# Order of the value and key projections, precision of the cross attention and loading of the feed-forward weights in a decoder layer

**Trace summary.** How to read it: one execution, slowest core, us unless ns; L and a number is a source line. 1 busy time by engine, 2 the same in 40 slices (tenths; PEclk the granted TensorE clock), 3 DMA queues, 4 the chain that set the end, 5 groups by cost and what they waited for, 6 DMA issues and landing times.

```text
span 423.8 us, 5033 instructions; the slowest of 8 cores (416.3 to 423.8 us)
## 1 busy us (share of the span) xinstructions
PE 394.4 (93%) x1862; PEld 327.6 (77%) x1862; DVE 252.9 (60%) x319; ACT 231.0 (55%) x402; POOL 154.8 (37%) x178
## 2 busy tenths in 40 slices
PE   8797979999999999999999999998696997999976
PEld 8575868888778889898888888896574776887765
DVE  3699615333898464629000033938699999878662
ACT  3887256424675366658011164767845665678550
POOL 4853002201463052335200030344436655555580
PEclk9999999999999999999999999999979799899989
DMA  6993554233030110134000053089999279999911
GB/s 138 348 321 111 128 175 145 76 120 128 2 100 4 47 47 6 51 67 180 2 0 2 0 169 130 2 247 297 344 312 329 108 259 298 326 273 378 301 50 51
DMA packets 18889, 64.31 MB, mean 152 GB/s; under 512 B 2224, under 2 KB 2224, under 8 KB 17328
## 3 DMA queue, kind: packets, MB, share of 16 engines
q1 hardware_dynamic: 18864, 63.98, 47.0%
HBM read 63.45 MB, written 0.52 MB: 151 GB/s over the span
## 4 chain that ended last, share of the span: by engine, by line
PE 61%; DVE 19%; DMA 10%; ACT 5%; issue 4%; SPq 1%; ACTq 0%
PE ps L337 48%; PE ps L507 4%; PE ps L604 4%; DVE w_l_S L321 4%; DMA w_raw_V<-in_w 3%; PE ps L584 3%; DMA mem_nat<-in_memn 3%; DVE x_l L1312 3%; DVE dn_l L977 2%; DMA wo_raw<-in_wout 2%; DMA wk_raw<-in_wkv 2%; DVE w_l_hB L321 1%; DVE w_l_V L321 1%; DVE sq_acc L998 1%; DVE w_l_hA L321 1%
## 5 line engine op out<-in xcount | busy, mean ns | idle before, releaser
L337 PE MATMUL ps<-x_h,wk_h 128*128 128x512 f32 x128 | 52.3, 408 | 2.9 <-DVE x_l L1312 2.0
L337 PE MATMUL ps<-w_h_S,x_h 128*128 128x512 f32 x128 | 49.9, 390 | 1.4 <-DVE k_f L407 1.4
L337 PE MATMUL ps<-x_h,wk_l 128*128 128x512 f32 x128 | 50.0, 391 | 0.0
L337 PE MATMUL ps<-x_l,wk_h 128*128 128x512 f32 x128 | 49.9, 390 | 0.0
L529 DVE SCALAR_TENSOR_TENSOR sp_f<-ps,sp_f 128x320 f32<-128x320 f32 (+2 forms) x24 | 13.0, 557 | 61.8 <-ACT sp_f L524 61.8
L337 PE MATMUL ps<-w_l_S,x_h 128*128 128x512 f32 x128 | 49.8, 389 | 0.0
L337 PE MATMUL ps<-w_h_S,x_l 128*128 128x512 f32 x128 | 49.8, 389 | 0.0
L977 POOL TENSOR_TENSOR dn_l<-dn_raw,dn_h 128x1024 fp32r<-128x1024 f32 x11 | 29.5, 2683 | 41.5 <-ACT dn_h L970 34.4
L414 ACT ACTIVATE v_f<-ps,st 128x512 f32<-128x512 f32 x16 | 11.0, 688 | 57.2 <-PE ps L337 57.2
L363 POOL TENSOR_TENSOR wk_l<-wk_raw,wk_h 128x512 fp32r<-128x512 f32 x16 | 22.7, 1439 | 33.3 <-ACT wk_h L359 33.3
L434 DVE TENSOR_TENSOR wq_l<-wq_raw,wq_h 128x512 fp32r<-128x512 f32 x20 | 13.8, 713 | 31.9 <-ACT wq_h L430 31.9
(11 more groups left out here) (218 smaller groups left out, 1003.5 us busy)
## 6 DMA issues: line engine op xcount, KB each, us to landing
w_raw_S<-in_w SPq DMA_DIRECT2D x22, 512.0 KB, 10.4
dn_raw<-in_wdown SPq DMA_DIRECT2D x11, 1024.0 KB, 9.6
w_raw_hB<-in_w SPq DMA_DIRECT2D x12, 512.0 KB, 12.9
w_raw_V<-in_w SPq DMA_DIRECT2D x12, 512.0 KB, 12.9
wq_raw<-in_wq SPq DMA_DIRECT2D x20, 256.0 KB, 3.1
wo_raw<-in_wout SPq DMA_DIRECT2D x10, 512.0 KB, 6.9
wk_raw<-in_wkv SPq DMA_DIRECT2D x16, 256.0 KB, 3.0
w_raw_hA<-in_w SPq DMA_DIRECT2D x8, 512.0 KB, 15.3
```

The lines of the kernel that those rows point to most:

```text
L337: mm = pe.matmul(dst, a, b, start=first and i == 0, stop=last and i == 2, skip_group_check=skip)
```

**Timings so far.**

| | before |
|---|---|
| median of 3 runs, us (lowest to highest) | 427.43 (426.09 to 440.06) |
| profiled execution: its own time, us | 425.55 |
| its span on the slowest core, us (all cores) | 423.8 (416.3 to 423.8) |
| PE busy, us (share) | 394.4 (93%) |
| DVE busy, us (share) | 252.9 (60%) |
| ACT busy, us (share) | 231.0 (55%) |
| POOL busy, us (share) | 154.8 (37%) |

**Reference program.**

```python
hn = rms_norm(x, attn_norm)
q, k, v, xq = split_cols(hn @ w_in, [1024, 1024, 1024, 256])
z = einsum('bhqd,bhkd->bhqk', q, k) * SCALE
log_fail = where(past, log_sigmoid(-z), 0.0)
after = cumsum(log_fail, reverse=True) - log_fail
a = where(past, exp(log_sigmoid(z) + after), 0.0)
mix = einsum('bhqk,bhkd->bhqd', a, v)
cross = cross_attention(xq, mem, mem_norm, w_mem_kv, xq_norm, xk_norm)   # softmax over 256 memory tokens
x = x + concatenate([mix, cross]) @ w_out                                # 1280 x 1024
h = rms_norm(x, ffn_norm)
x = x + (silu(h @ w_gate) * (h @ w_up)) @ w_down
```

**Change tried.** The value blocks of half 1 and the keys are put in another order: values of pairs 4 to 7 are projected in pairs 0 to 3, keys of pairs 5 to 7 in pairs 3 to 5. The rounded keys keep four buffers in place of two, the values of the two halves have a tensor each. Cross attention (scores and weights times values) is computed in one plain float32 pass in place of three fp32r passes over split operands; it moves to pairs 3 to 5. The output projection's chunks are spread over pairs 5 to 7, and the first gate and up weights are loaded from pair 5 on. All low parts of the output, gate, up and down weights are made by VectorE; GpSimd keeps those of the key weights and casts three output chunks. Memory is laid out anew to allow this (not shown), and the weights of the memory projection are loaded whole at once.

```diff
-k_f = [at(f"k_f{b}", [P, S], F32, K_AT + 4 * KB * b) for b in range(2)]
+KR = 4
+k_f = [at(f"k_f{b}", [P, S], F32, K_AT + 4 * KB * b) for b in range(KR)]
...
-UNITS += [("K", 2, half) for half in HALVES] + [("K", 3, 1), ("C", 0, 0), ("C", 1, 0), ("K", 3, 0)]
-UNITS += [("K", p, half) for p in range(4, 6) for half in HALVES]
-UNITS += [("K", 6, 1)] + [("V", 1, t) for t in range(NT)] + [("K", 6, 0)]
-UNITS += [("K", p, half) for p in range(7, PAIRS) for half in HALVES]
+UNITS += [("V", 1, t) for t in range(4)] + [("K", 2, 1), ("V", 1, 4), ("K", 2, 0)]
+UNITS += [("V", 1, 5), ("K", 3, 1), ("V", 1, 6), ("K", 3, 0), ("V", 1, 7), ("K", 4, 1), ("K", 4, 0)]
+UNITS += [("C", 0, 0), ("C", 1, 0), ("K", 5, 1), ("K", 5, 0)]
+UNITS += [("K", p, half) for p in range(6, PAIRS) for half in HALVES]
...
-W5 = ["S", "S", "S"] + [("hB", "S", "V", "hA")[b % 4] for b in range(NF)]
+W5 = ["S", "", "S"] + [("hA", "hB", "S", "V")[b % 4] for b in range(NF)]
 WV0, WMEM, WV1, WF = 0, 1, 2, 3
-BY_POOL = {WV0: (3,), WMEM: (0, 1), WV1: (3,)}
-BY_POOL.update({WF + b: (3,) for b in range(NF)})
+BY_POOL = {WV0: (3,), WMEM: (0, 1), WV1: ()}
+BY_POOL.update({WF + b: () for b in range(NF)})
 def w5_name(i, q):
...
-    three(pe, bank(u), (xqt_h[:, x], xqt_l[:, x]),
-          (kb_h[:, x].rearrange("p h m -> p (h m)"), kb_l[:, x].rearrange("p h m -> p (h m)")), True, True
-          ).then_inc(s_unit, 1)
+    pe.matmul(bank(u), xqt[:, x], kb[:, x].rearrange("p h m -> p (h m)"), start=True, stop=True).then_inc(s_unit, 1)
...
-    pe.wait_ge(s_cv, CV_MV)
     for m in range(MT):
-        cols = slice(x * P, (x + 1) * P)
-        mm = three(pe, misc[:, 0:2 * P], (mv_h[:, m, cols], mv_l[:, m, cols]),
-                   (cp_h[x][:, m].rearrange("p h q -> p (h q)"), cp_l[x][:, m].rearrange("p h q -> p (h q)")),
-                   m == 0, m == MT - 1)
+        cols = slice(XW + x * P, XW + (x + 1) * P)
+        mm = pe.matmul(misc[:, 0:2 * P], mkv[:, m, cols], cpt[x][:, m].rearrange("p h q -> p (h q)"),
+                       start=m == 0, stop=m == MT - 1)
...
-OUT = (8, 9, 0, 1, 2, 3, 4, 5, 6, 7)
+OUT = (8, 0, 1, 2, 3, 9, 4, 5, 6, 7)
 def sp_wo(sp, i):
     if i == 0:
         sp.wait_ge(s_unit, done(("V", 1, NT - 1)))
+    elif i == 2:
+        sp.wait_ge(s_misc, turned(("A", 3)))
     elif i in (4, 5):
-        sp.wait_ge(s_unit, done(("K", PAIRS - 6 + i, 0)))
+        sp.wait_ge(s_unit, done(("K", i + 2, 0)))
+    elif i == 6:
+        sp.wait_ge(s_misc, turned(("CA", 1)))
+    elif i in (8, 9):
...
-def low_wo(eng, i):
-    if i == HIGH_BY_POOL:
-        eng.wait_ge(s_wohp, 1)
-    else:
-        eng.wait_ge(s_woh, sum(k != HIGH_BY_POOL for k in range(i + 1)))
-    eng.tensor_tensor(wo_l[i][:, :], wo_raw[i][:, :], wo_h[i][:, :].bitcast(F32), ALU.subtract
-                      ).then_inc(wo_low_count(i)[0], 1)
+def low_wo(dve, i):
+    by_pool = i in HIGH_BY_POOL
+    dve.wait_ge(s_wohp if by_pool else s_woh, sum((k in HIGH_BY_POOL) == by_pool for k in range(i + 1)))
+    dve.tensor_tensor(wo_l[i][:, :], wo_raw[i][:, :], wo_h[i][:, :].bitcast(F32), ALU.subtract).then_inc(s_wol, 1)
...
     for i in range(QR, QI):
         sp_wq(sp, i)
     sp.wait_ge(s_unit, done(("V", 0, NT - 1)))
-    sp_w5(sp, WMEM, range(2, 4))
-    for p in range(2, 7):
+    sp_w5(sp, WV1)
+    for p in range(2, 6):
         for h in range(2):
             sp_wk(sp, p, h)
-    sp.wait_ge(s_misc, turned(("CA", XP - 1)))
-    sp_w5(sp, WV1)
+    for i in range(2):
+        sp_wo(sp, i)
     for h in range(2):
-        sp_wk(sp, PAIRS - 1, h)
-    for i in range(4):
+        sp_wk(sp, 6, h)
+    for i in range(2, 4):
         sp_wo(sp, i)
-    sp.wait_ge(s_mfree, turned(("KT", 0)))
-    sp.wait_ge(s_cv, CV_MV)
-    sp.dma_start(x2[:, :], xo).then_inc(s_xr, 16)
-    for i in range(4, OC):
+    for h in range(2):
+        sp_wk(sp, 7, h)
+    for i in range(4, 6):
         sp_wo(sp, i)
     sp_w5(sp, WF)
+    for i in range(6, 8):
+        sp_wo(sp, i)
+    sp.dma_start(x2[:, :], xo).then_inc(s_xr, 16)
+    sp_w5(sp, WF + 1)
+    for i in range(8, OC):
+        sp_wo(sp, i)
     sp_down(sp, 0)
-    sp.wait_ge(s_wou, 4)
-    sp_w5(sp, WF + 1)
+    sp_w5(sp, WF + 2)
+    sp_w5(sp, WF + 3)
+    sp_down(sp, 2)
     sp_down(sp, 1)
-    sp.wait_ge(s_misc, turned(("A", PAIRS - 1)))
-    sp_w5(sp, WF + 2)
-    sp_down(sp, 2)
-    sp.wait_ge(s_unit, done(("O", 1, 0)))
-    sp_w5(sp, WF + 3)
     for b in range(4, NF):
-        if b > 4:
-            sp_down(sp, b - 1)
         sp.wait_ge(s_unit, done(("F", b - 4, 0)))
         sp_w5(sp, WF + b)
-        if b == 4:
-            sp_down(sp, b - 1)
-    sp_down(sp, NF - 1)
+        if b > 4:
+            sp_down(sp, b - 2)
+    for b in (NF - 2, NF - 1):
+        sp_down(sp, b)
...
+        if p == 2:
+            for h in range(2):
+                pool_wk(pool, 4, h)
+        if p == 3:
+            pool.wait_ge(s_unit, done(("V", 1, NT - 1)))
+            pool.memset(kb[:, :, :, :], 0.0).then_inc(s_const2, 1)
+            for h in range(2):
+                pool_wk(pool, 5, h)
+        if p == 4:
+            for h in range(2):
+                pool_wk(pool, 7, h)
+        if p + 1 < PAIRS:
+            pool_zero_totals(pool, p)
         if p == 0:
             for q in (2, 3):
                 for h in range(2):
                     pool_wk(pool, q, h)
-        if p + 1 < PAIRS:
-            pool_zero_totals(pool, p)
-        if p == 4:
-            pool_w5(pool, WV1)
-        if 1 <= p and p + 3 < PAIRS:
+        if p == 3:
             for h in range(2):
-                pool_wk(pool, p + 3, h)
-        if p == 6:
-            for i in (5, 6):
-                low_wo(pool, i)
-    pool_wo_high(pool, HIGH_BY_POOL)
-    low_wo(pool, 9)
-    for b in range(2):
-        pool_w5(pool, WF + b)
-    low_down(pool, 0, 1, s_dnp)
-    for b in range(1, NF):
-        low_down(pool, b, 1, s_dnp)
-        if b + 1 < NF:
-            pool_w5(pool, WF + b + 1)
+                pool_wk(pool, 6, h)
+        if p >= 5:
+            pool_wo_high(pool, HIGH_BY_POOL[p - 5])
...
     act_turn_cross_queries(act)
     for p in range(PAIRS):
...
             act_sp_high(act, p, g)
         for g in ORDER:
             act_totals_high(act, p, g)
-        if p == 1:
+        if p == 0:
+            for q in (2, 3):
+                act_w5(act, WV1, q)
+        if 1 <= p <= 3:
+            act_values_in(act, 1, 2 * p + 1)
+        if p == 2:
+            for h in range(2):
+                act_wk(act, 4, h)
+        if p == 3:
+            for h in range(2):
+                act_wk(act, 5, h)
             act_turn_mem_keys(act)
-        if p == 2:
-            act_cross_exp(act, 1)
-        if p in (2, 3):
-            act_turn_cross(act, p - 2)
         if p == 4:
-            for q in range(4):
-                act_w5(act, WV1, q)
+            for h in range(2):
+                act_wk(act, 7, h)
+            act_wo(act, 0)
+            act_wo(act, 1)
         if p == 6:
-            act_wo(act, 3)
+            act_wo(act, 5)
+        if last:
+            act_w5(act, WF, 0)
         for g in ORDER:
             act_weights(act, p, g)
         if p == 0:
+            act_mem_keys(act)
             for h in range(2):
                 act_wk(act, 2, h)
-            act_mem_keys(act)
+            act_values_in(act, 1, 0)
             for h in range(2):
                 act_wk(act, 3, h)
-        if p == 1:
-            act_cross_exp(act, 0)
-        if p in (2, 3):
-            act_heads(act, ("CA", p - 2), PAIRS + p - 2)
-        if 1 <= p and p + 3 < PAIRS:
+            for t in (1, 2):
+                act_values_in(act, 1, t)
+        if p in (1, 2):
+            act_values_in(act, 1, 2 * p + 2)
+        if p == 3:
+            for x in range(XP):
+                act_cross_exp(act, x)
             for h in range(2):
-                act_wk(act, p + 3, h)
+                act_wk(act, 6, h)
         if p == 4:
-            for t in range(NT):
-                act_values_in(act, 1, t)
-        if p == 5:
-            for i in range(3):
+            for i in (2, 3):
                 act_wo(act, i)
+        if p in (4, 5):
+            act_heads(act, ("CA", p - 4), PAIRS + p - 4)
         if p == 6:
-            for i in (4, 5, 6, 7):
-                act_wo(act, i)
+            act_wo(act, 7)
+    act_w5(act, WF, 1)
     act_wo(act, 9)
-    act_w5(act, WF, 0)
     act_heads(act, ("A", PAIRS - 1), PAIRS - 1)
-    for q in range(1, 4):
+    for q in (2, 3):
         act_w5(act, WF, q)
-    act_w5(act, WF + 1, 0)
     for c in range(KC):
         act_ffn_high(act, c)
-    for q in range(1, 4):
+    for q in range(2):
         act_w5(act, WF + 1, q)
     act.wait_ge(*read_count(("O", 1, 0)))
     act.activation(junk[:, :], x2[:, :], ACT.Square, accum_out=SS2).then_inc(s_ln, 1)
...
     act.activation(ln_2, SS2, ACT.Ln, bias=eps_col, scale=1.0 / D).then_inc(s_ln, 1)
     act.wait_ge(s_ln, 9)
     act.activation(R2, ln_2, ACT.Exp, scale=-0.5).then_inc(s_rs, 1)
```

(207 more changed lines are left out.)

123 lines of the change are left out of this document (53 added, 70 removed).

**Predicted.** TensorE was taken to set the pace in the pairs and, after the change, the feed-forward. Gains of 21 and 2 us less 4 us of waits and 2 us of late splits net 17 us: 410 us, between 400 and 421 us.

**Effect.** Change in run time: +1.5%.

| | before | changed |
|---|---|---|
| median, us | 426.87 | 434.19 |
| ratio of the times | 1 | 1.0147, 95% interval 1.0087 to 1.0208 |
| profiled execution: span of the slowest core, us | 423.8 | 429.9 |
| scores of pair 0 begin, us (slowest core) | 107.4 | 114.0 |
| from there to the first gate product, us | 199.6 | 208.7 |

The kernel became slower by 1.5%. The last three rows are three stages, read from TensorE's timeline: two lose 6.6 and 9.1 us, the feed-forward part gains 9.7 us. In both kernels another 3.2 us, VectorE's last addition and the store, stand behind the last matmul. On all eight cores the same holds: medians 106.5, 198.3 and 111.1 us before, 112.4, 208.7 and 103.1 us after.

What follows compares the result with a forecast made beforehand.

Steps and rivals of the forecast that it cites:

- filler moved among pairs conserves its work: In the pairs TensorE sets the pace, its longest-waited line costing 2.6 us in all, so moved filler keeps its worth.
- 4 us of waits in pairs 6 and 7: Pair 6 loses a half of the keys (5.5 us of filler); TensorE may wait for the softplus chain, 4 us in all.
- a gain of 2 us: Ahead of the feed-forward stage: the shorter split there gives 2 us more.
- one half of keys fewer: Pair 6 loses a half of the keys: 24 of the block's 36 matmuls, 5.5 us of filler.
- The forecast gain: Feed-forward: TensorE, no longer starved by VectorE's splits, sets the pace; stage falls from 117 to 96 us, gain 21 us.
- 2 us for late splits at the start: Start of the feed-forward: the first blocks' splits are still late, a loss of 2 us.
- forecast as 7.6 us: VectorE per feed-forward block: 6 x 1.13 us of splits plus about 0.8 us for the hidden product and its low part.
- 93 us: Feed-forward at TensorE's pace: 11 blocks of 8.22 us of matmuls plus 0.22 us for the turn.
- 3 us of tail: End of the feed-forward stage: 3 us added to the 93 us of blocks, making 96 us.
- counted as nothing on TensorE: Cross attention in plain float32 saves casts on engines that don't bound; its effect on TensorE was taken as nothing.
- The way to a loss: Softplus chain held up 2 to 3 us per pair, 20 us in all; splits near 2 us; about 440 us; slower: 0.07.

**Why the prediction was wrong.**

The forecast was 410 us, a gain of 17 us; measured were 434.2 us and a loss of 6.1 us between the two profiled spans. The main cause is the place of two output chunks in TensorE's order: with these two alone moved behind, 8 us came back. By stage, before minus after:

- **Ahead of pair 0.** The forecast counted nothing there. It lost 6.6 us (pair 0's scores at 114.0 us, not 107.4). The change loads all 2 MB of the memory projection's weights at once, ahead of the second memory row block. ScalarE's in-order queue stood 9.2 us until those rows had landed, TensorE ran dry, and its clock was 1.2 GHz for a while after: the granted clock from 60 to 80 us was 0.74. With the second 1 MB loaded later, the square of the rows began at 58.4 us in the mean over eight cores, not at 61.4 us (57.8 before the change). Of the 5.6 us that pair 0's scores had moved back in the mean, this edit together with the one of the next point gave back 3.2 us in one run and 1.6 us in another, so the rest of this loss has no shown cause. The failed step is the premise that only the last pairs and the feed-forward part change.
- **Pairs.** The forecast said that filler moved among pairs conserves its work, and put 4 us of waits in pairs 6 and 7 against a gain of 2 us: a net loss of 2 us. Measured were 9.1 us: from pair 0's scores to the first gate product it took 208.7 us in place of 199.6 (means of the cores 208.5 and 198.4). The failed step is an order that the forecast did not read: output chunk 4 stands ahead of pair 6's log sums and chunk 8 ahead of pair 7's weights times values, but VectorE makes their low parts only behind the pair's totals. TensorE waited 4.8 us for them and then ran at 1.2 GHz, where six matmuls took 2.90 us and not 1.40. With only those two chunks moved behind, the stretch from pair 5's scores to the first gate product fell on all eight cores: it took between 60.5 and 62.1 us, and then between 53.2 and 54.4 us. In the run that also loads the memory weights later, the whole stage took 200.4 us in the mean, 2.0 us more than before. So the forecast's net 2 us was near for all but these two places in a queue, though it counted one half of keys fewer behind pair 5's scores, and there are two fewer.
- **Feed-forward.** The forecast gain was 21 us, less 2 us for late splits at the start; the measured one 9.7. Part of its mechanism held: with GpSimd off, VectorE's splits took 1.22 us in the mean, and from 320 us on the clock was full where it had been 0.83. GpSimd's share put back lengthened the stage by 4.4 to 5.9 us, but there TensorE waited 3.2 us for one of GpSimd's own splits, so the run shows what GpSimd's share costs and not that VectorE's longer splits are the cost; the rest of the 9.7 us was not taken apart. What failed is the step from busy time to pace: VectorE's work per block, forecast as 7.6 us and measured as 7.9, is less than TensorE's 8.4, and yet the period was 9.2 us. In between the hidden product is turned on TensorE, rounded and followed by the first cast on ScalarE, and VectorE only waits, as its next split stands behind them. With the first cast and split moved ahead of the hidden product the period fell to 8.43 us and the stage, up to TensorE's last matmul, from 103.1 to 97.8 us on an undisturbed core. The forecast had 93 us for that, without its 3 us of tail, and 2 us for the start.
- **Transfers** were not in the sum. The first feed-forward load went out at 274.0 us in place of 278.4, not much earlier, as it stands in one queue behind two output chunks that wait for the last keys, and the third and fourth block's loads wait until 301 us. The DMA share was 0.99 at 309 GB/s from 340 to 380 us. With the two chunks moved, the memory weights loaded later and the first cast and split moved ahead, all in one kernel, ScalarE waited 11.2 us for down weights on one core, and the 5 us that the last of these had brought alone shrank to 0.8 us in the mean. The Trainium skill's HBM Reference, under Specifications (TRN2), gives an effective 358 GB/s per core with both cores of a pair streaming. The windows of 20 and 40 us at a DMA share of 0.98 to 1.00 in these traces show 283 to 343 GB/s, somewhat less, and single windows of 2 us up to 404 GB/s, which is more.
- **Cross attention** in one float32 pass was counted as nothing on TensorE. The chain shows 1.72 us for its scores and twice 0.86 us for its values. One wait is new with its move: the turn of its weights in pair 5 stands 1.5 us until VectorE has read the bank that both use. No run separates what the lower precision alone is worth.

That the loss comes in the main from the first two points, and that the rest of the change is worth having, is shown by the two chunks moved and the memory weights loaded later in one kernel: on cores with a mean granted clock of 0.965 or more it had a mean span of 416.0 us (32 cores), as against 426.5 us for the changed kernel (34, on another chip) and 422.1 us for the kernel before (44, the same chip). The way to a loss that the forecast had named, a softplus chain held up in each of eight pairs and splits that stay near 2 us, did not come about: the splits took 1.22 us, and from pair 0's scores to pair 5's the kernel took 146.8 us in place of 138.7, with about 11 us of keys more in it.

The Trainium skill's SBUF page (SBUF — State Buffer, section "Who interferes with whom") says that a VectorE instruction with two inputs in SBUF contends with a GpSimd instruction that reads SBUF. The traces agree in kind: the same subtraction took 2.0 us in the mean for the down weights beside GpSimd before the change, and 1.22 us without it.

**What to carry to other kernels.**

Before moving work between stages, list for every piece that is put ahead of something what it waits for and who makes that, in the order of the maker's queue; filler that waits for the chain it is meant to hide is no filler. When a stage is judged by an engine's busy time per block, follow one block around through all engines and add the time in which that engine can only wait. Look at what a load is put in front of, in its transfer queue and in the in-order queue of the engine that reads the next transfer.

**What was not expected of the hardware.**

A hole of 3.8 us in TensorE's work was followed by some 6 us at a granted clock of 0.50 (290 to 296 us), so that what ran there cost 2.6 us on top of the wait; a hole of 1.5 us at 266 us in the same trace left the clock at 1.00. But three holes of 0.7 to 1.0 us between 306 and 312 us, none of them long by itself, were followed by 0.50 as well (310 to 316 us). In some executions the granted clock stood at 0.81 over whole stretches with TensorE busy, on some pairs of cores and not on others: in one execution cores 4 and 5 had a mean of 0.88 and 0.87, cores 6 and 7 one of 0.98 and 0.99. At 0.81 a feed-forward block took 9.7 us, whether VectorE's loop allowed 9.2 or 8.4 us.
